# Reordering the steps of the gate/up iterations in a two-layer encoder: four plain steps, then seven short ones

## The edit

The order of the steps in "three", the steps before which P, R and W are summed, and the order in which the units are loaded. The matmuls of an iteration and their operands are the same.

```diff
     elif order == "three":
-        sums = {2: "P", 6: "R", 9: "W", 13: "p", 15: "r", 16: "w"}
-        steps = [A(8), A(10), ("outer", a, 0), ("P", -1, 0), B(8), ("corner", b, 0), ("outer", a, 2), ("R", -1, 0), B(10), ("Q", -1, 0), ("W", a, 0),
+        sums = {4: "P", 7: "R", 9: "W", 13: "p", 15: "r", 16: "w"}
+        steps = [A(8), A(10), B(8), B(10), ("outer", a, 0), ("P", -1, 0), ("corner", b, 0), ("outer", a, 2), ("R", -1, 0), ("Q", -1, 0), ("W", a, 0),
                  ("outer", a, 4), A(6), B(6), ("p", -1, 4), A(12), ("r", -1, 4), ("w", a, 4), ("q", -1, 4), A(14), ("c", b, 4), B(12), B(14)]
-        units = [(a, 8), (a, 0), (b, 0), (b, 8), (a, 4), (b, 4), (a, 12), (b, 12)]
+        units = [(a, 8), (b, 8), (a, 0), (b, 0), (a, 4), (b, 4), (a, 12), (b, 12)]
```

## The program it belongs to

```python
def swiglu(h, w_gate, w_up, w_down):          # h: 256 x 2048, w_gate and w_up: 2048 x 5632
    return (jax.nn.silu(h @ w_gate) * (h @ w_up)) @ w_down
# for each of two layers
x = x + mixed
h = rms_norm(x, ffn_norm_w[layer])
x = x + swiglu(h, w_ffn_gate[layer], w_ffn_up[layer], w_ffn_down[layer])
```

## Where the time went without the edit

| what | value |
|---|---|
| median of the runs | 2048.54 us |
| the profiled execution, its own time | 2047.64 us |
| its span | 2045.8 us |
| PE busy | 2029.5 us (99%) |
| DVE busy | 1670.5 us (82%) |
| ACT busy | 1107.9 us (54%) |
| POOL busy | 221.1 us (11%) |
| PE waits that the list of waits shows: turn_zb L1593 for DVE w_lo | 7.3 us, 13 times, longest 0.8 |
| all other PE waits in that list | 5.2 us |
| adding DMA raw<-raw (L716), issue to landing, min/median/max | 4.8 / 5.1 / 10.0 us, 52 issues |
| short wide steps on PE, in the chain of waits from 708.81 to 717.06 | 1.36 to 1.40 us each |
| tsum L1055 on DVE waiting for raw<-in_w_up | 31.3 us, 20 times |

### One profiled run, no edit

How to read it: one execution, slowest core, us unless ns; L and a number is a source line. 1 busy time by engine, 2 the same in 40 slices (tenths; PEclk the granted TensorE clock), 3 DMA queues, 4 the chain that set the end, 5 groups by cost and what they waited for, 6 DMA issues and landing times.

```text
span 2045.8 us, 23527 instructions
## 1 busy us (share of the span) xinstructions
PE 2029.5 (99%) x9128; PEld 1664.2 (81%) x9128; DVE 1670.5 (82%) x1841; ACT 1107.9 (54%) x1322; POOL 221.1 (11%) x323
## 2 busy tenths in 40 slices
PE   9999999999999999999999999999999999999999
PEld 8878888788877888778888888888788878888787
DVE  7777689988799887997666777689988799887996
ACT  6565565554455554555455455565554555645553
POOL 1010101110011100111111110101110011100110
PEclk9999999999999999999999999999999999999999
DMA  9665777776677766778767877777776677766775
GB/s 333 216 216 183 239 224 237 230 245 227 205 251 228 243 229 205 249 227 277 246 214 246 267 225 224 246 222 231 231 252 227 201 243 228 258 223 201 244 226 185
DMA packets 228015, 475.75 MB, mean 233 GB/s; under 512 B 11376, under 2 KB 11392, under 8 KB 227648
## 3 DMA queue, kind: packets, MB, share of 16 engines
q1 hardware_dynamic: 197600, 392.72, 56.3%
q0 software_dynamic: 29888, 79.40, 15.7%
q10 hardware_dynamic: 416, 2.13, 0.3%
HBM read 422.82 MB, written 29.36 MB: 221 GB/s over the span
## 4 chain that ended last, share of the span: by engine, by line
PE 54%; DVE 21%; issue 10%; DMA 10%; ACT 4%; POOL 2%; DVEq 0%; SPq 0%; POOLq 0%
PE acc L1537 14%; PE acc L1538 14%; PE acc L1543 14%; DVE w_lo L1036 9%; DMA spread<-blocks 3%; DMA blocks<-folded 3%; PE turn_zb L1593 3%; ACT w_hi L783 3%; DVE tsum L1055 2%; PE turn_zb L1590 2%; PE turn_zb L1589 2%; PE acc L1590 2%; PE acc L1589 2%; PE acc L1593 2%; DVE folded L1169 1%
## 5 line engine op out<-in xcount | busy, mean ns | idle before, releaser
L1036 DVE TENSOR_TENSOR w_lo<-raw,w_hi 128x1024 fp32r<-128x1024 f32 (+1 forms) x764 | 896.1, 1190 | 190.8 <-ACT w_hi L783 187.9
L783 ACT ACTIVATE w_hi<-raw 128x1024 fp32r<-128x1024 f32 (+1 forms) x764 | 771.8, 1031 | 461.9 <-PE acc L1543 362.6
L1537 PE MATMUL acc<-w_hi,xT_hi 128*128 128x512 f32 x1504 | 588.1, 391 | 1.5 <-ACT w_hi L783 1.5
L1538 PE MATMUL acc<-w_hi,xT_lo 128*128 128x512 f32 x1504 | 586.2, 390 | 0.0
L1543 PE MATMUL acc<-w_lo,xT_hi 128*128 128x512 f32 x1504 | 402.2, 389 | 0.0
L1537 PEld LDWEIGHTS acc<-w_hi,xT_hi 128*128 128x128 f32 x1504 | 282.3, 188 | 62.9 <-ACT w_hi L783 1.6
L1538 PEld LDWEIGHTS acc<-w_hi,xT_lo 128*128 128x128 f32 x1504 | 282.4, 188 | 59.4
L1543 PEld LDWEIGHTS acc<-w_lo,xT_hi 128*128 128x128 f32 x1504 | 282.3, 188 | 59.0
L1537 PE MATMUL acc<-w_hi,m_hi 128*128 128x512 f32 x796 | 310.3, 390 | 0.0
L1538 PE MATMUL acc<-w_hi,m_lo 128*128 128x512 f32 x796 | 309.8, 389 | 0.0
L783 ACT ACTIVATE w_hi<-tsum 128x1024 fp32r<-128x1024 f32 (+1 forms) x156 | 139.5, 894 | 279.2 <-DVE tsum L1055 267.9
(11 more groups left out here) (221 smaller groups left out, 1831.0 us busy)
## 6 DMA issues: line engine op xcount, KB each, us to landing
raw<-in_w_gate SPq DMA_DIRECT2D x88, 1024.0 KB, 5.5
raw<-in_w_up SPq DMA_DIRECT2D x88, 1024.0 KB, 6.1
raw<-in_w_down SPq DMA_DIRECT2D x88, 1024.0 KB, 5.6
raw<-in_w_qkv SPq DMA_DIRECT2D x48, 1024.0 KB, 7.0
raw<-in_w_out SPq DMA_DIRECT2D x32, 1024.0 KB, 5.2
raw<-in_w_in SPq DMA_DIRECT2D x26, 1024.0 KB, 5.9
blocks<-folded POOLq DMA_DIRECT2D x42, 512.0 KB, 4.2
spread<-blocks POOLq DMA_DIRECT2D x168, 128.0 KB, 2.9
```

The lines of the kernel that those rows point to most:

```text
L783: nc.scalar.activation(w_hi[:, h.slot, 0:1 if h.kind in SINGLES else 2, :], source(h), ACTF.Copy).then_inc(hi_ready, 1)
L1036: nc.vector.tensor_tensor(w_lo[:, h.slot, wide, :], source(h), f32(w_hi[:, h.slot, wide, :]), ALU.subtract).then_inc(lo_ready, 1)
L1537: nc.tensor.matmul(dst, hi[:, h.k0 + k, at], wh, start=h.opens and k == 0, stop=False)
L1538: nc.tensor.matmul(dst, lo[:, h.k0 + k, at], wh, start=False, stop=False)
```

## Timing with the edit

Change in run time: +1.3%.

The changed kernel takes 2075.02 us (median of 4 runs, 2069.46 to 2080.44) where the kernel before takes 2048.08 us (4 runs, 2045.75 to 2051.88): a ratio of 1.013, 95% interval 1.0094 to 1.0165. It is slower by 27 us.

What follows compares the result with a forecast made beforehand. The prediction took TensorE to bound the kernel, busy for 2029.5 of 2045.8 us. From 2048.5 us it took off a gain of 4 and added 14 of new waits: 2058.5 us, predicted as 2058 with a range of 2044 to 2076.

Steps and rivals of the forecast that it cites:

- TensorE reaches Q 17.8 us after it starts the iteration: TensorE's arrival at Q: four plain and five short steps, 10.9 + 6.9 us, from 310.7 to 328.5.
- The bounce ends and the adding DMA is issued at 323.0: GpSimd's queue: bounce issued at 316.1, its last DMA back ends about 6.9 us later, at 323.0; Q's adding DMA comes behind.
- The DMA lands 5.1 us after its issue: Q's adding DMA on GpSimd: lands 5.1 us after its issue, at 328.2.
- more where it queues: TensorE's wait for Q: longer than 0.9 us where the adding DMA queues behind the four DMAs back; no size given.
- A wait of 0.9 us each, 16 x 0.9 = 14 us: TensorE before Q: about 0.9 us lost in each of 16 iterations that follow a gate/up iteration, 14 us in all.
- start of the iteration at 310.7: TensorE's assumed start of the iteration, 310.7, from which its arrival at Q at 328.5 was counted.
- the end of ScalarE's work: ScalarE's rounding of Q after the adding DMA lands at 328.2: 1.1 us, ending at 329.4.
- A gain of 4 us: VectorE's sum p no longer waits 1.85 us; two more plain steps for hidden tile and fold: 4 of 7.3 us saved.
- The way to the other side: Adding DMA lands in its least 4.8 us or bounce runs earlier: Q just in time, only the gain left, 2044 us.

## Afterwards

### Why the prediction was right, and where its terms were off

**The main cause.** GpSimd issues its DMAs in one fixed order. The sum P moved from step 2 to step 4 and thereby across the fold of the iteration before, so the DMA that makes Q's weights fell behind the whole bounce: one DMA out, a wait for it, four DMAs back. It was issued at 323.7 us instead of 314.9 us, and TensorE waits for Q in each of the 16 iterations with a bounce (25.9 us in all, from start to start of its matmuls) and in none of the four without. With the new order of steps kept and this DMA alone issued before the bounce again, the kernel took 2050.4 us for 2075.0; with the old order kept and the DMA alone put behind the bounce, 2092.3 us for 2048.3. The row of short steps is not the cause: with Q moved from the sixth to the last of the eight that stand in a row, and GpSimd's order left as it is, the kernel took 2038.7 us.

The prediction named this mechanism, the 16 iterations and the direction. Its 2058 us was 17 us short, and the measured 2075 us lies near the upper end of its range, 2076: the mechanism was right, and the terms of the sum were too small. Point by point:

- *TensorE reaches Q 17.8 us after it starts the iteration.* Right: from 357.12, the start of the iteration's first matmul, to 374.95 is 17.8 us.
- *The bounce ends and the adding DMA is issued at 323.0.* Right within the 1.15 us by which that run's iteration began later: 323.7.
- *The DMA lands 5.1 us after its issue.* Right for the likely case: ScalarE starts on Q 5.06 to 5.14 us after the issue in 10 of the 16. In the other six it is 5.3 to 6.7 us. The prediction only mentioned this tail ("more where it queues") and gave it no time; it adds some 4.6 us in all.
- *A wait of 0.9 us each, 16 x 0.9 = 14 us.* This is the step that was mis-sized. Against the kernel with Q two steps later, the 16 iterations are 709.9 - 674.5 = 35.4 us longer, 2.2 us each. In the eleven without a dip of the clock it is 1.6 us. For one of these the rows give 1.29 us before Q's first matmul, where the prediction had 0.9. Over the 16 iterations the wait before that matmul is 25.9 us, 1.6 us each, where it had 14. What was off is TensorE's arrival. The prediction had put its start of the iteration at 310.7, where VectorE begins to read the last sums (L1212); TensorE's next matmul had started at 310.38, and in the 16 iterations it starts 0.3 to 1.1 us before that instruction, 0.74 us on average (0.76 in the kernel before). So TensorE came to Q 0.7 us earlier than the sum had it. Q's first matmul starts 18.7 us after L1212 on average, just where the prediction put the end of ScalarE's work: there a slightly earlier issue (12.1 us after L1212 for 12.3) and the slow landings cancel. About 0.3 us an iteration is lost in a second gap before the matmuls with w_lo, which comes 1.1 us behind w_hi.
- *Nothing was set down for the clock.* After five of the 16 waits, those of 1.62, 1.68, 2.24, 3.10 and 2.50 us in the row of PE, the granted clock fell to 0.50, the lower of its two levels, 1.2 GHz, for some 3.4 us. By the starts of the matmuls the dips cost 1.6 to 1.7 us each, 8.2 us in all. The 11 other waits, up to 1.69 us, had none, so a length alone does not tell. The Trainium skill has the rule in "TensorE: Matmul & The Clock Gate", section "HAM oscillation — how this bites in real kernels": waits between matmuls can take the clock down, and the work behind each wait then runs cold. The trace agrees that dips follow waits: with the waits filled by matmuls on unused data, the mean clock was 1.000 and no dip was left.
- *A gain of 4 us.* Mis-sized too, on the other side: 683.9 - 674.5 = 9.4 us against the kernel with Q later. The prediction took 4 of the 7.3 us that the row of PE shows, and that row understates what TensorE lost: by the starts of its matmuls it was 13.9 us in these 16 iterations before the change and 4.3 us with Q later. Among them is a gap at P, in which VectorE has the fold to do before the w_lo of P, between two short steps. In the trace of before P's matmul with w_lo starts at 361.58, 0.98 us behind the one before it:

```profile
359.13 1.30 DVE L1169 STREAM_TRANSPOSE folded<-hid 128x512 f32<-128x512 f32 x2
360.35 1.18 DVE L1036 TENSOR_TENSOR w_lo<-tsum,w_hi 128x1024 fp32r<-128x1024 f32 x1
...
360.60 0.39 PE L1590 MATMUL turn_zb<-w_hi,s_lo 128*128 128x512 f32 x1
361.58 0.73 PE L1593 MATMUL turn_zb<-w_lo,s_hi 128*128 128x512 f32 x2 [0.59 <-DVE w_lo L1036]
```

The new order has two plain steps there.

The two differences add up: 709.9 - 683.9 = 35.4 - 9.4 = 26.0 us, to which the profiled execution adds 5 us outside these iterations. The way to the other side that the prediction named (the DMA landing in its least 4.8 us, the gain left) was not open: the 4.8 us was a smaller DMA's, the one of 256 KB for the single-step q. Of the 32 adding DMAs of 512 KB in the kernel before, none landed in less than 4.99 us. With Q 2.7 us later the gain was there.

### What to carry to other kernels

When a step is moved, look at every queue whose order is derived from step numbers: a DMA whose operands are ready at the same time as before can end up behind another chain that waits for its own round trip. Compare where the consumer arrives with where that queue can issue, and give the consumer slack; two short steps were enough here, and turned a loss of 27 us into a gain of 10. A wait's row in a list of waits need not be its length: count from one start to the next. On an engine that is busy 99% of the time, count a new wait with what follows it: the second operand that is late too, the slow tail of the DMA's landings, and the clock. Take the time at which an engine arrives from that engine's own rows.

### What the runs showed of the hardware

- The granted clock went to 0.50 for some 3.4 us after waits of TensorE as short as 1.6 us in the row of PE (1.62 us before the matmul at 331.14), and not after others of the same length (1.62 us at 1680.48, 1.69 us at 1984.34), nor after a longer one, of 2.76 us at 1197.1, with the wait before Q filled. Of the changed kernel's four runs, those at a mean clock of 0.998 and 0.999 took 2069.5 and 2071.5 us, those at 0.995 and 0.994 took 2078.6 and 2080.4 us.
- The adding DMA of 512 KB from SBUF to SBUF took 5.1 us from issue to landing at the median of 32 and 9.7 us at most in the changed kernel; the 20 of 256 KB took 4.7 us at the median. The Trainium skill, "DMA: Bandwidth & Descriptors", section "Anatomy of one DMA — SWDGE (gpsimd) path", gives a fit for one such DMA that comes to an estimate of 3.2 us for this size (2.0 us and 524,288 bytes at 436 bytes per ns); the trace has 1.9 us more, for a DMA that also adds.
- A wait of 2.6 us for `kT_lo` in the q/k/v stage, with a dip of the clock behind it, is in the changed kernel's profile and not in the profile before. It also came with the wait before Q filled (2.8 us, no dip) and with Q two steps later (3.0 us, a dip), and as 0.6 us with the new order and the DMA first. The first three have the adding DMA behind the bounce and the new order; the stage's code is the same. It goes with a late landing of a bounce (10.6 us of waiting for the DMA out, for 8.6 us before). Why it lands later was not tested.
